# The seventh product's weight sum on GpSimd in an eight-core encoder block

**Trace summary.** The page is one execution under the profiler, slowest core; times in us unless marked ns, Lnnn a source line. Parts: engine busy times, 40 slices in busy tenths (PEclk is TensorE's granted clock), DMA queues, the critical chain, the costliest instruction groups (busy, mean ns, idle before and its releaser), DMA issues.

```text
span 1286.0 us, 24706 instructions; the slowest of 8 cores (1281.7 to 1286.0 us)
## 1 busy us (share of the span) xinstructions
PE 1250.7 (97%) x8508; PEld 806.9 (63%) x8508; DVE 907.2 (71%) x1499; ACT 535.3 (42%) x1039; POOL 232.9 (18%) x300
## 2 busy tenths in 40 slices
PE   5899999999999999999999999999999999999997
PEld 3667767766666655666545766744566764466687
DVE  4656777745533389788777778787778778767667
ACT  4635666652332342344322354342244342224355
POOL 1024554430001040000001000010000000110063
PEclk9999999999999999999999999999999999999999
DMA  9894343344887015353555544445544535575515
GB/s 218 216 156 84 67 66 55 63 67 67 218 186 121 1 33 99 67 95 63 87 86 98 99 84 82 83 75 101 105 75 91 96 59 93 91 125 97 100 67 198
DMA packets 41962, 126.41 MB, mean 98 GB/s; under 512 B 4584, under 2 KB 8944, under 8 KB 41328
## 3 DMA queue, kind: packets, MB, share of 16 engines
q0 software_dynamic: 28688, 97.38, 44.1%
q1 hardware_dynamic: 13152, 27.45, 6.5%
HBM read 213.78 MB, written 8.39 MB: 173 GB/s over the span
## 4 chain that ended last, share of the span: by engine, by line
PE 92%; DMA 3%; DVE 2%; issue 1%; ACT 1%; SPq 0%; POOL 0%; DVEq 0%; ACTq 0%; POOLq 0%
PE ps L869 35%; PE ps L701 17%; PE ps L865 9%; PE ps L866 9%; PE ps L757 9%; PE ps L965 4%; PE ps L826 2%; PE ps L852 2%; DMA arena<-xB 2%; DMA arena<-xA 1%; PE ps L744 1%; PE ps L729 1%; PE ps L677 1%; PE ps L720 1%; PE ps L666 1%
## 5 line engine op out<-in xcount | busy, mean ns | idle before, releaser
L869 PE MATMUL ps<-arena 128*128 128x512 bf16 x2128 | 470.6, 380 | 2.3 <-DVE arena L1600 2.1
L869 PEld LDWEIGHTS ps<-arena 128*128 128x128 bf16 x2128 | 208.3, 98 | 242.3 <-issue 4.4
L865 PE MATMUL ps<-arena 128*128 128x256 bf16 x1120 | 248.8, 273 | 2.9 <-DVE arena L1556 2.0
L866 PE MATMUL ps<-arena 128*128 128x257 bf16 x1120 | 248.7, 273 | 0.0
L701 PE MATMUL ps<-arena 128*128 128x342 bf16 (+1 forms) x1536 | 235.9, 308 | 0.1
L701 PEld LDWEIGHTS ps<-arena 128*128 128x128 bf16 x1536 | 146.3, 97 | 68.7 <-issue 0.4
L865 PEld LDWEIGHTS ps<-arena 128*128 128x128 bf16 x1120 | 109.6, 98 | 22.9 <-issue 4.1
L866 PEld LDWEIGHTS ps<-arena 128*128 128x128 bf16 x1120 | 109.6, 98 | 19.9 <-issue 0.3
L757 PE MATMUL ps<-arena 128*128 128x344 bf16 (+1 forms) x768 | 112.6, 308 | 1.6 <-DVE arena L1495 1.1
L1600 DVE TENSOR_TENSOR arena<-ps,arena 128x513 f32<-128x513 f32 (+1 forms) x64 | 44.1, 689 | 89.0 <-PE ps L866 53.7
L757 PEld LDWEIGHTS ps<-arena 128*128 128x128 bf16 x768 | 74.6, 98 | 39.3 <-issue 3.6
(11 more groups left out here) (162 smaller groups left out, 1708.2 us busy)
## 6 DMA issues: line engine op xcount, KB each, us to landing
arena<-w_gate POOLq DMA_DIRECT2D x44, 512.0 KB, 7.3
arena<-w_up POOLq DMA_DIRECT2D x44, 512.0 KB, 7.1
arena<-w_dn POOLq DMA_DIRECT2D x48, 384.0 KB, 5.2
arena<-w_in POOLq DMA_DIRECT2D x32, 512.0 KB, 5.3
arena<-xT SPq DMA_DIRECT2D x16, 513.0 KB, 16.9
arena<-w_out POOLq DMA_DIRECT2D x16, 512.0 KB, 5.4
y<-arena SPq DMA_DIRECT2D x12, 512.0 KB, 3.3
arena<-xB SPq DMA_DIRECT2D x16, 321.0 KB, 17.5
```

Source lines behind the costliest of these rows:

```text
L865: e.matmul(to[:, 0:256], lhsT=lhs, rhs=m.h7[:, x, i, 0:256], start=start, stop=last, skip_group_check=True)
L866: ins = e.matmul(to[:, 256:513], lhsT=lhs, rhs=m.h7[:, x, i, 256:513], start=start, stop=last, skip_group_check=True)
L869: ins = e.matmul(to, lhsT=lhs, rhs=rhs, start=start, stop=last, skip_group_check=True)
```

**Timings so far.**

| | before |
|---|---|
| median of 3 runs (lowest to highest) | 1286.37 us (1286.21 to 1379.58) |
| the profiled execution: its time / its span | 1287.03 us / 1286.0 us |
| TensorE busy | 1250.7 us (97%) |
| VectorE busy | 907.2 us (71%) |
| ScalarE busy | 535.3 us (42%) |
| GpSimd busy | 232.9 us (18%) |
| TensorE's share of the chain that ended last | 92% |
| granted TensorE clock, by core | 0.995 to 0.999 |

**Reference program.**

```python
h = rms_norm(x, attn_norm_w)
q, k, v, gate_b, gate_c, u = split(h @ w_in)
attn = banded_attention(q, k, v, sinks)            # window of 128 tokens to each side
conv = gate_b * dwconv3(gate_c * u, mix_conv_w, mix_conv_b)
x = x + concat(rms_norm(attn), rms_norm(conv)) @ w_out
h = rms_norm(x, ffn_norm_w)
g = dwconv3(h @ w_gate, ffn_conv_w, ffn_conv_b)    # three taps along the tokens
x = x + (silu(g) * (h @ w_up)) @ w_down
return rms_norm(x, final_norm_w)
```

**Patch.**

`w_seven` moves from VectorE's program to GpSimd's and counts on a semaphore of its own, `w7`, for which the seventh product waits. VectorE's count `ws` then rises by 3 a unit in place of 4. On GpSimd the sum of unit k - 1 stands behind the load of unit k; it waits for its weights and for the unit's differences.

```diff
--- before.py
+++ after.py
@@ -415,6 +415,7 @@
         self.o_add = s("o_add")
         self.sq2 = s("sq2")
         self.xw2 = s("xw2")
+        self.w7 = s("w7")
         self.hp = s("hp")
         self.et = s("et")
         self.esl = s("esl")
@@ -565,6 +566,13 @@
                 dst, src = m.rawq[sl][:, 2 * f:2 * f + 2, :], (dt["w_gate"] if kind == "g" else dt["w_up"])[2 * p + f]
             e.dma_start(out=dst.rearrange("p a b -> p (a b)"), in_=src).then_inc(s.d_raw[2 * sl + f], 16)
 
+    def w_seven(k):
+        raw = m.moved_weights(k)[0]
+        for f in range(2):
+            e.wait_ge(s.d_raw[2 * ((k + UQ) % 3) + f], 16 * ((k + UQ) // 3 + 1))
+        e.wait_ge(s.ws, 3 * k + 1)
+        e.tensor_tensor(out=raw[:, 1, :], in0=raw[:, 1, :], in1=raw[:, 3, :], op=ALU.add).then_inc(s.w7, 1)
+
     def load_wdl(b):
         e.dma_start(out=m.wdl[b].rearrange("p a b -> p (a b)"), in_=dt["w_dl"][b]).then_inc(s.d_wdl[b], 16)
 
@@ -617,13 +625,17 @@
     load_unit(1)
     e.wait_ge(s.up_mm, 4)
     load_unit(2)
+    w_seven(0)
+    w_seven(1)
     for k in range(3, NU):
         e.wait_ge(s.y7, k - 2)
         load_unit(k)
+        w_seven(k - 1)
         if k == KIND.rindex("d") + 3:
             load_wdl(2)
     e.wait_ge(s.y7, NU - 2)
     load_wdl(0)
+    w_seven(NU - 1)
     e.wait_ge(s.y7, NU - 1)
     load_wdl(1)
     e.wait_ge(s.n3, NU)
@@ -888,7 +900,7 @@
         product(k, 0, raw[:, 3], B11M12, KIND[k] != "g").then_inc(s.n0, 1)
 
     def sum_y4(k):
-        e.wait_ge(s.ws, 4 * k + 1)
+        e.wait_ge(s.ws, 3 * k + 1)
         e.wait_ge(s.y_seed, k + 1)
         product(k, 1, m.moved_weights(k)[1][:, T4], B22).then_inc(s.y4, 1)
 
@@ -897,7 +909,7 @@
         product(k, 0, m.moved_weights(k)[1][:, T3], B11).then_inc(s.n3, 1)
 
     def sum_y1(k):
-        e.wait_ge(s.ws, 4 * k + 2)
+        e.wait_ge(s.ws, 3 * k + 2)
         e.wait_ge(s.z_seed, k + 1)
         if k == 0:
             e.wait_ge(s.hs, 2)
@@ -911,14 +923,14 @@
         product(k, 2, m.moved_weights(k)[0][:, 0], B21).then_inc(s.z2, 1)
 
     def sum_v6(k):
-        e.wait_ge(s.ws, 4 * k + 3)
+        e.wait_ge(s.ws, 3 * k + 3)
         e.wait_ge(s.v_seed, k + 1)
         if k == 0:
             e.wait_ge(s.hs, 3)
         product(k, 3, m.moved_weights(k)[0][:, 2], B11M21).then_inc(s.v6, 1)
 
     def sum_y7(k):
-        e.wait_ge(s.ws, 4 * k + 4)
+        e.wait_ge(s.w7, k + 1)
         if k == 0:
             e.wait_ge(s.hs, 5)
         product(k, 1, m.moved_weights(k)[0][:, 1], B12).then_inc(s.y7, 1)
@@ -1572,13 +1584,8 @@
 
     def w_six(k):
         raw = m.moved_weights(k)[0]
-        e.wait_ge(s.ws, 4 * k + 1)
+        e.wait_ge(s.ws, 3 * k + 1)
         e.tensor_tensor(out=raw[:, 2, :], in0=raw[:, 2, :], in1=raw[:, 0, :], op=ALU.add).then_inc(s.ws, 1)
-
-    def w_seven(k):
-        raw = m.moved_weights(k)[0]
-        e.wait_ge(s.ws, 4 * k + 1)
-        e.tensor_tensor(out=raw[:, 1, :], in0=raw[:, 1, :], in1=raw[:, 3, :], op=ALU.add).then_inc(s.ws, 1)
 
     def taps(p, f):
         c, a, g = 2 * p + f, m.tmp[f], m.g[f]
@@ -1777,7 +1784,6 @@
     e.wait_ge(s.hs, 3)
     h_diff(B22, B21, B21)
     w_six(0)
-    w_seven(0)
     h_diff(B12, B22, B12)
     for k in range(NU):
         kind, p, j = UNITS[k]
@@ -1802,7 +1808,6 @@
             take_n(k)
             take_v(k)
             w_six(k + 1)
-            w_seven(k + 1)
         elif kind == "u":
             up_12(k)
             if after:
```

**Outcome.** Slower: a run takes 0.94% more time than it did.

| | before | after |
|---|---|---|
| median (lowest to highest) | 1287.05 us (1286.21 to 1379.58, 4 runs) | 1299.04 us (1298.61 to 1299.76, 4 runs) |
| the profiled execution: its time / its span | 1287.03 / 1286.0 us | 1299.76 / 1298.7 us |
| TensorE busy | 1250.7 us | 1248.4 us |
| VectorE busy | 907.2 us | 913.5 us |
| GpSimd busy | 232.9 us | 370.5 us |

The ratio of after to before is 1.0094, with a 95% interval of 1.008 to 1.0108: 12 us slower. The highest time of before is a disturbed execution, which the ratio leaves out. 65 of TensorE's 8508 matmul records are missing from the trace of after, so its busy time there is a little too low.

A forecast was written before the change was run, and what follows sets the result against it. TensorE was taken to bound the feed-forward stage; about 1.0 us of stall in each of some 17 up units after gate units gave 1286 + 17 = 1303 us, with a range of 1284 to 1320 us.

The forecast's parts named there:

- the wrong route: Up unit after gate unit: GpSimd's sum delays VectorE's taps, the sixth sum's subtraction, ScalarE's seed, next product; about 1.0 us.
- That nothing was to be won: Feed-forward stage: TensorE's longest wait for VectorE is 2.1 us, once, so unloading VectorE returns a few us at most.
- That the sum's own length on GpSimd does not matter: Seventh sum on GpSimd: 3 us long, ready about a whole unit before the seventh product, so no TensorE stall.
- That GpSimd disturbs VectorE, and that it shows on the taps behind a gate unit: Up unit after a gate unit: the sum overlaps two tap instructions; VectorE loses 1.7 us per sum.
- The step that failed: Up unit after a gate unit: the end of the sixth sum's subtraction on VectorE was said to release ScalarE's seed.
- the other place: ScalarE's seed after the sixth sum's subtraction: the next unit's product starts some 0.6 to 0.7 us after that seed.
- The sum: Up units after gate units: 1.7 less 0.7 gives about 1.0 us of TensorE stall in some 17 units, 17 us.
- The other side: bf16 operands on GpSimd disturb VectorE little, all slack holds and short waits go: 1284 us; faster by over 2%: 0.01.

**Why the prediction of 1303 us came near with the wrong route.**

The main cause of the measured 12 us: in 16 of 64 units GpSimd's sum stands in the way of VectorE's first tap instruction (2.37 us in place of 1.28), on which the second tap and then ScalarE's silu wait, behind which ScalarE's clearing of the next gate unit's bank is queued, for which TensorE waits. With the sum undone in these 16 units alone the kernel took 1285.87 us, and with the clearing moved ahead of the silu 1285.53 us, against 1299.04 us for the change and 1287 us for the kernel before.

- **That nothing was to be won.** Right. TensorE had waited 5.2 us in all in the feed-forward stage. With all 64 sums off VectorE, or 48 of them, and the collision made harmless, the kernel took 1285.5 to 1285.9 us, 1 to 1.5 us below before, hardly more than the intervals.
- **That the sum's own length on GpSimd does not matter.** Right: 2.1 to 2.4 us, and no wait of TensorE for it. The prediction had put it at 3 us.
- **That GpSimd disturbs VectorE, and that it shows on the taps behind a gate unit.** Right in kind. The size was off: 1.7 us of VectorE per sum was forecast, 1.09 us was measured. The prediction gave no working for the 1.7; its row, 3.36 us in place of 1.28, is 2.1 us longer and comes from a stretch in which three instructions of GpSimd followed on one another. Here one GpSimd instruction of 2.1 us starts 0.84 us ahead of the first tap, while VectorE still waits for ScalarE, and only about what is left of it is lost; the second tap is not touched.
- **The step that failed: "to the subtraction of the sixth sum (L1615), whose end releases ScalarE's seed (L1201)".** It does not release it. The row of before does name the subtraction in front of the seed, but the name is inferred from what ended last, 0.11 us earlier, and the end of the n0 product was 0.05 us before that. The program counts differently: in these places the seed of unit k waits for the n0 product of its own unit and for a count of k - 1 on `v_out`, which the subtraction of unit k - 2 brings, long done. In the kernel with the clearing moved ahead the seed starts 0.98 us before the subtraction of its own unit ends. The route that does count was not looked for: second tap, silu, clearing, product. In the kernel before the clearing ended at 823.14 us and the product began at 823.60, 0.46 us apart, where the prediction had reckoned 0.6 to 0.7 at the other place.
- **The sum.** Forecast: 1.7 - 0.7 = 1.0 us in each of 17 units, 17 us. Measured: the first tap is 1.09 us longer. The clearing had ended 0.46 us ahead of the product, and a product that waits for it starts 0.14 to 0.15 us behind it, so 0.32 us of slack were free, and 1.09 - 0.32 = 0.77 us is what the pair of units became longer. Times 16 (the last up unit has no unit behind it to sum for) that is 12.3 us. The place in the prediction and the true one were alike enough in slack and in count that the total came within 4 us. That was luck: where the clearing ended 2.05 us ahead of the product, in the kernel with it moved ahead of the silu, the same collision cost nothing, as collisions do in the other 48 units.
- **The other side.** That bf16 operands on GpSimd would disturb VectorE little did not come about: both the float32 tap and the bfloat16 sixth sum were held.

The Trainium skill bears on this. Its page "SBUF — State Buffer", section "SBUF: two separate sides", says that VectorE and GpSimd share one pair of SBUF ports under an exclusive lock: a VectorE instruction with two inputs in SBUF and a GpSimd instruction that reads SBUF shut each other out for a whole instruction, whichever began first. This case's trace agrees: after the change a held tap ended 1.09 us after GpSimd whether it had started 0.25 or 0.84 us into GpSimd's instruction, and the instruction with one operand in PSUM kept its 0.68 us. With that rule the length of the hold could have been estimated ahead, by setting the start of GpSimd's instruction, at the end of the differences, beside the start of the first tap.

The page "GPSIMD Engine Reference", section "Elementwise — side-by-side cycle accounting", gives 4497 ns for a float32 addition of 2048 columns on GpSimd; half of that is an estimate of 2.25 us for 1024 columns. The trace has 2.12 us where nothing stood in its way, in bfloat16.

**What to carry to other kernels.**

Work moved to GpSimd is not out of VectorE's way: ask which VectorE instruction with two SBUF operands it will meet, and what waits for that one. The cost is set by where they meet and not by how long they overlap; the same overlap cost 12 us on the way to the silu and nothing on a sum that is wanted a unit later, and a reordering of two ScalarE instructions, or one more wait on GpSimd, took the 12 us away. Before a slack is read off a row, check the releaser's name against the semaphore count in the program, above all where two candidates end within 0.1 us.

**What the runs showed of the hardware.**

A VectorE instruction held up by GpSimd shows as a longer busy time (2.37 us against 1.28) and not as idle time, so the busy time of VectorE rose from 907.2 to 913.5 us while it had 64 instructions fewer. GpSimd waits in the same manner: its 1024-wide sum took 2.12 us when it began with VectorE idle and 2.43 us when a sum of VectorE had begun 0.23 us before it:

```profile
813.20 0.69 DVE L1583 TENSOR_TENSOR arena<-arena 128x1024 bf16<-128x1024 bf16 x1
...
813.43 2.43 POOL L574 TENSOR_TENSOR arena<-arena 128x1024 bf16<-128x1024 bf16 x1 [2.38 <-DVE arena L1579]
```

GpSimd's spans in the trace are rough, so the 0.3 us is less sure than the 1.09 us, which came out as 1.07 to 1.09 us in all 19 held taps.
